# Moving the block differences of two feed-forward units from VectorE to GpSimd in a one-core transformer block

## The chip, the cores and the metric

The kernel runs on one core of a Trainium2 chip. A core has a matrix engine (TensorE, PE in the profile), VectorE (DVE), ScalarE (ACT), GpSimd (POOL) and SyncE (SP), which issues most of the DMA transfers. Each engine takes its own instructions in order, and they wait for one another through semaphores. The metric is the time of one execution on the device in microseconds (us), the median of several runs.

## What is computed

The reference is one residual block over 1024 positions of width 1024 in float32. The first half (retention, forgetting attention and their merge) ends in a residual addition. The second half is a feed-forward layer with a hidden width of 2816, and only its beginning matters here:

```python
h2 = modulate(rms_norm(x, norm2_w[l]), sh2, sc2)
ffn = (jax.nn.silu(h2 @ w_gate[l]) * (h2 @ w_up[l])) @ w_down[l]
x = x + g2[:, None, :] * ffn
```

## The kernel before

Every float32 matrix product is done as three products of parts. ScalarE rounds an operand to a high part, VectorE or GpSimd subtracts it from the operand, which gives the low part, and TensorE adds high x high, high x low and low x high. These are the matmul lines L1391, L1392 and L1393 of the profile in the feed-forward layer.

The products `h2 @ w_gate` and `h2 @ w_up` are taken with a scheme of seven products in place of eight for two by two blocks (Strassen's, in Winograd's form). `h2` lies in the tile `macc` in four blocks, named by `block_of_h(dh, th, kp)`: the half of the width, the half of the positions, and which two of the four 128-wide pieces of the half (`kp` is 0 or 1). From them seven "units" 0 to 6 are made, and each is split into a high part (`unit_hi`, ScalarE, L1895) and a low part (`lo`, VectorE, recorded under L2069) in the tile of its own, `act_q[u]`. Units 0, 3 and 5 are blocks as they are. The other four are differences, made by `block_sums(u)` (recorded under L2568), each in two instructions of 128x1024 elements, one for each `kp`:

- unit 1 is block (0,1) minus block (0,0)
- unit 4 is block (1,1) minus block (0,1)
- unit 2, the third unit, is block (1,1) minus unit 1, and is written to the tile `quad_t`
- unit 6, the seventh unit, is block (1,0) minus unit 2

VectorE works in an order written out by hand: low 0, differences 1, low 3, differences 4, low 1, differences 2, low 5, differences 6, low 4, low 2, low 6. ScalarE makes the high parts in the order 0, 3, 1, 5, 4, 2, 6. The semaphore `h_sum` counts finished differences, `h_hi` high parts, `h_lo` low parts, and `h_mda` the normalized pieces that ScalarE writes to `macc` (L1882).

TensorE multiplies the units by the weights of the first pair of gate and up columns in the order of `UNIT_RUN`: units 0 and 3, then unit 0 by the first weights of the second pair of columns, then units 1, 5, 4, 2, 6. Each is a run of twelve matmuls (four 128-deep steps of three products) into a bank of `ps`. The eighth run needs no new unit; the run that follows unit 6 belongs to the second pair. Then VectorE combines the banks (recorded under L2069 as `b_cb`, `b_fb`), ScalarE copies a bank away (`snapshot`, L1966), and the loop over the remaining pairs of columns follows, in which GpSimd makes the weights' sums (L888) and low parts (L893), ScalarE their high parts (L1838). After it come the down-projection and the last norm.

GpSimd has its weights ready up to the first sum of the second pair before the stretch begins, scales three rows of the residual (L920), and then waits until VectorE has finished all but the last low part:

```python
            pool.wait_ge(h_lo, H_ALL - 1)
            gate_up_units(1, (1,))
            for p in range(2, FT):
                gate_up_units(p)
```

Of the kernel before, what the change touches and what calls it, by code (L numbers as in the profile page):

```python
# [10 lines left out]
ALU = mybir.AluOpType  # L11
# [62 lines left out]
def hybrid_block(nc, x, c, ada_w, ada_b, norm1_w, w_in, b_f, ret_proj, fox_proj, w_out, norm2_w,  # L74
# [20 lines left out]
    with ctx:  # L95
# [3 lines left out]
        def sem(name):  # L99
            return ctx.enter_context(nc.semaphore(name))  # L100
# [188 lines left out]
        LATER_BASE = (0, 0, 0, 32, 16, 0, 0)  # L289
        s_mod = sem("s_mod")  # L290
        s_modT = sem("s_modT")
        s_causal = sem("s_causal")
        s_rowout = sem("s_rowout")
        s_amul = sem("s_amul")
# [46 lines left out]
        u_sum, u_hi, u_rdy, u_used, h_tr, h_mdd, h_mda = r_sw, r_m, r_chain, r_rot, r_hi, r_qk, r_v  # L341
        AFTER_QK = 4 * RH
        h_sum, h_hi, h_lo, x_sum = r_sc, r_st, r_sthi, r_stlo
        AFTER_ST = 2 * RH
# [109 lines left out]
        def block_of_h(dh, th, kp):  # L454

            return macc[:, 4 * th:4 * th + 4, dh * HALF + kp * 2 * P:dh * HALF + (kp + 1) * 2 * P]

        def unit_source(u, kp):

            if u == 2:  # L460
                return quad_t[:, :, kp * 2 * P:(kp + 1) * 2 * P]
            dh, th = {0: (0, 0), 1: (0, 0), 3: (1, 0), 6: (1, 0), 4: (0, 1), 5: (1, 1)}[u]
            return block_of_h(dh, th, kp)

        def by_k(rows):

            return rows.rearrange("p b (k c) -> p b k c", c=P)

        def unit_part(u, hl, kp):

            return act_q[u][:, hl, 2 * kp:2 * kp + 2, :].rearrange("p k (b c) -> p b k c", c=P)
# [11 lines left out]
        def h_op(u, kp):  # L483

            return AFTER_ST + 2 * PLACE[u] + kp + 1
# [261 lines left out]
        def _(pool):  # L747
# [134 lines left out]
            def gate_up_units(p, parts=(0, 1)):  # L882

                A = [[raw[:, p % 2, j, 4 * e:4 * e + 4, :].rearrange("p k c -> p (k c)") for e in range(2)] for j in range(2)]
                S1, S2 = wsum[:, 0], wsum[:, 1]

                def total(o, a, b, op):
                    pool.tensor_tensor(o, a, b, op).then_inc(u_sum, 1)  # L888

                def low(u, src):  # L890
                    n = Q7 * p + u
                    pool.wait_ge(u_hi, AFTER_QK + n + 1)
                    pool.tensor_tensor(wu[:, n % RING, 1, :], src, f(wu[:, n % RING, 0, :]), ALU.subtract).then_inc(u_rdy, 1)  # L893

                if 0 in parts:
                    pool.wait_ge(u_raw[p % 2], 32 * (p // 2) + 32)
                    if p > 0:
                        pool.wait_ge(u_rdy, AFTER_QK + Q7 * (p - 1) + 3)
                    total(S1, A[1][0], A[1][1], ALU.add)
                    low(0, A[0][0])  # L900
                    pool.wait_ge(u_sum, AFTER_QK + 4 * p + 1)
                    total(S2, S1, A[0][0], ALU.subtract)
                if 1 in parts:
                    low(1, S1)
                    total(A[1][0], A[0][0], A[1][0], ALU.subtract)
                    pool.wait_ge(u_sum, AFTER_QK + 4 * p + 2)
                    low(2, S2)
                    low(3, A[0][1])
                    pool.wait_ge(u_rdy, AFTER_QK + Q7 * p + 4)
                    total(A[0][1], A[0][1], S2, ALU.subtract)  # L910
                    low(4, A[1][0])
                    pool.wait_ge(u_sum, AFTER_QK + 4 * p + 4)
                    low(5, A[0][1])
                    low(6, A[1][1])
# [3 lines left out]
            for t in POOL_ROWS:  # L918
                pool.wait_ge(n_r, TT + t + 1)
                pool.tensor_scalar(macc[:, t, :], resid[:, t, :], stat[:, 3, t:t + 1], None, ALU.mult).then_inc(n_xp, 1)  # L920

            pool.wait_ge(h_lo, H_ALL - 1)
            gate_up_units(1, (1,))
            for p in range(2, FT):
# [571 lines left out]
        def _(act):  # L1496
# [389 lines left out]
            def unit_hi(u):  # L1886

                for kp in range(2):
                    if u in (0, 3):
                        act.wait_ge(h_mdd, AFTER_QK + 4 * (u // 3) + 2 * kp + 2)  # L1890
                    elif u == 5:
                        act.wait_ge(h_mda, AFTER_QK + 4 + 2 * kp + 2)
                    else:
                        act.wait_ge(h_sum, AFTER_ST + {1: 0, 4: 2, 2: 4, 6: 6}[u] + kp + 1)
                    act.activation(unit_part(u, 0, kp), by_k(unit_source(u, kp)), ACT.Copy).then_inc(h_hi, 1)  # L1895

            unit_hi(0)
            for d in range(4):
                mod_block(d)
            unit_hi(3)  # L1900
            weight_hi(8)
            weight_hi(9)
# [3 lines left out]
            for u in (1, 5, 4, 2, 6):  # L1906
                unit_hi(u)
# [156 lines left out]
        def _(dve):  # L2064
# [6 lines left out]
            def lo(dst_lo, value, dst_hi):  # L2071

                return tt(dst_lo, value, f(dst_hi), ALU.subtract)
# [477 lines left out]
            def block_sums(u):  # L2551

                for kp in range(2):
                    if u == 1:
                        dve.wait_ge(h_mda, AFTER_QK + 2 * kp + 2)
                        dve.wait_ge(h_lo, h_op(0, kp))
                        a, b = block_of_h(0, 1, kp), block_of_h(0, 0, kp)
                    elif u == 4:
                        dve.wait_ge(h_mda, AFTER_QK + 4 + 2 * kp + 2)
                        dve.wait_ge(h_sum, AFTER_ST + kp + 1)  # L2560
                        a, b = block_of_h(1, 1, kp), block_of_h(0, 1, kp)
                    elif u == 2:
                        a, b = block_of_h(1, 1, kp), unit_source(1, kp)
                    else:
                        dve.wait_ge(h_lo, h_op(3, kp))
                        dve.wait_ge(h_sum, AFTER_ST + 4 + kp + 1)
                        a, b = block_of_h(1, 0, kp), unit_source(2, kp)
                    dve.tensor_tensor(unit_source(u, kp), a, b, ALU.subtract).then_inc(h_sum, 1)  # L2568

            for u in UNIT_ORDER:  # L2570
                for kp in range(2):
                    dve.wait_ge(h_hi, h_op(u, kp))
                    lo(unit_part(u, 1, kp), by_k(unit_source(u, kp)), unit_part(u, 0, kp)).then_inc(h_lo, 1)
                if u == 0:
                    block_sums(1)
                elif u == 3:
                    block_sums(4)
                elif u == 1:
                    block_sums(2)
                elif u == 5:  # L2580
                    block_sums(6)

            def combine(o, a, b, op):
                tt(o, a, b, op).then_inc(c_comb, 1)
# [222 lines left out]
```

## Time and profile before

| | before |
|---|---|
| median of 3 runs | 1914.07 us (1913.51 to 1916.42) |
| the profiled execution's own time | 1914.74 us |
| its span, from the first to the last instruction | 1912.9 us |
| TensorE busy | 1850.2 us, 97% of the span |
| VectorE busy | 1095.0 us, 57% |
| ScalarE busy | 639.4 us, 33% |
| GpSimd busy | 962.1 us, 50% |

The span is that of one profiled execution. The 1.8 us between its span and its time lie ahead of the first and behind the last instruction. Busy shares are means over the whole span. An engine can be the one that others wait for in a short stretch and idle in the next, so a change in one stretch is read from that stretch's rows. Times in rows of a timeline are counted from the start of the span, and the last bracket of such a row tells how long the engine stood idle before it and what ended that.

### The profile page before, as it was taken

The numbers are of one execution on the slowest core, as the hardware profiler recorded it, in microseconds if no ns is written. First come the engines' busy times: TensorE is split into PE (matmuls) and PEld (weight loads), VectorE is DVE, ScalarE is ACT, GpSimd is POOL, SyncE is SP. The second block draws the span as 40 slices with busy tenths as digits, with TensorE's granted clock in tenths as the row PEclk, the third lists the DMA queues.
The fourth block names the chain that finished last, engine by engine and source line by source line (L and its number), as shares of the span: only waits on it lengthen the run. The fifth ranks groups of instructions, "written<-read, shape, count | busy, mean of one in ns | idle before, by whom it ended". The sixth has DMA issues, their size and how long they took to land.

```text
span 1912.9 us, 24108 instructions
## 1 busy us (share of the span) xinstructions
PE 1850.2 (97%) x8706; PEld 1535.2 (80%) x8706; DVE 1095.0 (57%) x1644; ACT 639.4 (33%) x1155; POOL 962.1 (50%) x589
## 2 busy tenths in 40 slices
PE   4989999999999999999999999989999999999998
PEld 3878888888878788888878888777888888878887
DVE  6875354554665766565564444384555555556637
ACT  5541323233323223332231001274444444442123
POOL 1234344351777775536317546829788878800000
PEclk8999999999999999999999999999999999999999
DMA  9462111020544434222105222223444444399764
GB/s 387 179 202 40 45 30 49 24 66 15 204 158 146 164 114 154 76 72 72 43 23 198 55 65 69 76 88 100 142 150 150 164 138 158 124 382 373 294 224 173
DMA packets 177265, 257.49 MB, mean 135 GB/s; under 512 B 9209, under 2 KB 121753, under 8 KB 174881
## 3 DMA queue, kind: packets, MB, share of 16 engines
q1 hardware_dynamic: 167458, 222.75, 34.6%
q10 hardware_dynamic: 9728, 33.67, 4.9%
q8 instruction: 51, 0.84, 0.2%
q14 instruction: 28, 0.23, 0.0%
HBM read 186.89 MB, written 69.51 MB: 134 GB/s over the span
## 4 chain that ended last, share of the span: by engine, by line
PE 84%; DVE 5%; ACT 2%; issue 2%; DMA 2%; POOL 1%; ACTq 0%; DVEq 0%; POOLq 0%
PE ps L931 51%; PE ps L1391 10%; PE ps L1393 10%; PE ps L1392 10%; PE ps L1287 1%; DMA b_da<-f_units 1%; DVE b_macc L2069 1%; DVE b_probs L2389 1%; POOL b_wu L893 1%; DVE b_macc L2174 0%; PE ps L1153 0%; DVE b_probs L2408 0%; PE ps L1223 0%; DMA b_macc<-in_ada_w 0%; DVE b_pT L2069 0%
## 5 line engine op out<-in xcount | busy, mean ns | idle before, releaser
L931 PE MATMUL ps<-b_hT,b_w_split 128*128 128x512 f32 x3104 | 757.8, 395 | 0.8 <-DVE b_macc L2069 0.8
L931 PEld LDWEIGHTS ps<-b_hT,b_w_split 128*128 128x128 f32 x3104 | 569.1, 188 | 111.8 <-DVE b_macc L2069 1.2
L765 POOL TENSOR_TENSOR b_spare<-b_w_stage 1x1 f32<-1x1 f32 x80 | 19.9, 249 | 486.6 <-PE ps L931 446.8
L1391 PE MATMUL ps<-b_act_q,b_wu 128*128 128x512 f32 x616 | 240.6, 391 | 7.8 <-ACT b_snap L1966 3.5
L1393 PE MATMUL ps<-b_act_q,b_wu 128*128 128x512 f32 x616 | 240.2, 390 | 0.0
L1392 PE MATMUL ps<-b_act_q,b_wu 128*128 128x512 f32 x616 | 240.1, 390 | 0.0
L766 POOL TENSOR_SCALAR b_w_split<-b_w_stage 128x1024 fp32r<-128x1024 f32 x80 | 221.2, 2764 | 0.2
L768 POOL TENSOR_TENSOR b_w_split<-b_w_stage,b_w_split 128x1024 fp32r<-128x1024 f32 x80 | 195.4, 2443 | 6.7
L893 POOL TENSOR_TENSOR b_wu<-b_raw,b_wu 128x512 fp32r<-128x512 f32 x110 | 165.7, 1516 | 56.5 <-ACT b_wu L1838 56.3
L1391 PEld LDWEIGHTS ps<-b_act_q,b_wu 128*128 128x128 f32 x616 | 115.8, 188 | 33.9 <-issue 8.8
L2069 DVE TENSOR_TENSOR b_cb<-ps,b_snap 128x512 f32<-128x512 f32 x66 | 45.4, 687 | 166.1 <-PE ps L1393 165.4
L1393 PEld LDWEIGHTS ps<-b_act_q,b_wu 128*128 128x128 f32 x616 | 115.8, 188 | 24.2
L1392 PEld LDWEIGHTS ps<-b_act_q,b_wu 128*128 128x128 f32 x616 | 115.8, 188 | 24.0
L2069 DVE TENSOR_TENSOR b_macc<-ps,b_macc 128x512 f32<-128x512 f32 x176 | 114.3, 685 | 28.5 <-PE ps L931 28.5
L1757 ACT ACTIVATE b_probs<-b_probs,b_smax 128x128 f32<-128x128 f32 (+3 forms) x64 | 49.8, 778 | 192.9 <-DVE b_smax L2411 192.9
L1391 PE MATMUL ps<-b_db,b_da 128*128 128x512 f32 x280 | 109.0, 389 | 1.5 <-DMA b_da<-f_units 1.5
L1393 PE MATMUL ps<-b_db,b_da 128*128 128x512 f32 x280 | 108.9, 389 | 0.0
L1392 PE MATMUL ps<-b_db,b_da 128*128 128x512 f32 x280 | 108.9, 389 | 0.0
L2069 DVE TENSOR_TENSOR b_pT<-ps,b_pT 128x512 fp32r<-128x512 f32 (+1 forms) x96 | 53.3, 555 | 79.4 <-ACT b_pT L1774 79.4
L931 PE MATMUL ps<-b_kst,b_w_split 128*128 128x512 f32 x384 | 89.9, 391 | 0.0
L931 PE MATMUL ps<-b_fy,b_w_split 128*128 128x512 f32 x384 | 88.8, 390 | 0.0
L1774 ACT ACTIVATE b_pT<-ps 128x512 fp32r<-128x512 f32 (+1 forms) x96 | 46.1, 489 | 113.3 <-PE ps L1287 113.3
(241 smaller groups left out, 2954.1 us busy)
## 6 DMA issues: line engine op xcount, KB each, us to landing
f_units<-b_fu SPq DMA_DIRECT2D x70, 512.0 KB, 2.6
b_w_stage<-in_w_in SPq DMA_DIRECT2D x65, 512.0 KB, 4.0
down_units_d<-b_wd SPq DMA_DIRECT2D x66, 256.0 KB, 2.0
b_da<-f_units SPq DMA_DIRECT2D x11, 1536.0 KB, 6.2
b_dr<-down_units_d SPq DMA_DIRECT2D x14, 1024.0 KB, 9.9
b_da<-f_units SPq DMA_DIRECT2D x7, 2048.0 KB, 8.0
b_wd<-in_w_down SPq DMA_DIRECT2D x11, 1024.0 KB, 5.0
b_raw<-in_w_gate SPq DMA_DIRECT2D x22, 512.0 KB, 4.7
```

Source lines behind the costliest of these rows:

```text
L765: pool.tensor_tensor(spare[0:1, :], src[0:1, 0:1], src[0:1, 0:1], ALU.add)
L766: pool.tensor_scalar(hi, src, 1.0, None, ALU.mult).then_inc(w_hi[slot], 1)
L768: pool.tensor_tensor(lo, src, f(hi), ALU.subtract).then_inc(w_ready[slot], 1)
L893: pool.tensor_tensor(wu[:, n % RING, 1, :], src, f(wu[:, n % RING, 0, :]), ALU.subtract).then_inc(u_rdy, 1)
L931: return pe.matmul(o, l, r, start=start, stop=stop)
L1287: last = pe.transpose(ps[:, 4 + n % 2, blk(t - 4 * g)], probs[:, at:at + P], ident)
L1391: pe.matmul(o, l[0], r[0], start=begin and at == 0, stop=False, skip_group_check=go_on)
L1392: pe.matmul(o, l[0], r[1], start=False, stop=False, skip_group_check=go_on)
L1393: return pe.matmul(o, l[1], r[0], start=False, stop=at == end, skip_group_check=go_on)
L1757: act.activation(p, p, ACT.Exp, bias=smax[:, 1, t:t + 1], accum_out=smax[:, 2, t:t + 1]).then_inc(a_e, 1)
L1774: act.activation(pT2[:, n % 3, 0, c0:], ps[:, 4 + n % 2, c0:], ACT.Copy).then_inc(a_pthi, 1)
L2069: return dve.tensor_tensor(o, a, b, op)
```

## The change

The four instructions that make the differences of units 2 and 6 leave VectorE's queue. GpSimd gets them, between its scaled rows and its wait for VectorE's low parts, and counts them on a new semaphore `h_psum`. ScalarE's high parts of units 2 and 6 wait for that semaphore; those of units 1 and 4 wait for `h_sum` as before. The order of the rest is the same.

```diff
@@ sems
+        h_psum = sem("h_psum")
@@ gpsimd
                 pool.tensor_scalar(macc[:, t, :], resid[:, t, :], stat[:, 3, t:t + 1], None, ALU.mult).then_inc(n_xp, 1)
 
+            for kp in range(2):
+                pool.wait_ge(h_mda, AFTER_QK + 4 + 2 * kp + 2)
+                pool.wait_ge(h_sum, AFTER_ST + kp + 1)
+                pool.tensor_tensor(unit_source(2, kp), block_of_h(1, 1, kp), unit_source(1, kp),
+                                   ALU.subtract).then_inc(h_psum, 1)
+            for kp in range(2):
+                pool.wait_ge(h_lo, h_op(3, kp))
+                pool.wait_ge(h_psum, kp + 1)
+                pool.tensor_tensor(unit_source(6, kp), block_of_h(1, 0, kp), unit_source(2, kp),
+                                   ALU.subtract).then_inc(h_psum, 1)
             pool.wait_ge(h_lo, H_ALL - 1)
@@ scalar, unit_hi
+                    elif u in (1, 4):
+                        act.wait_ge(h_sum, AFTER_ST + {1: 0, 4: 2}[u] + kp + 1)
                     else:
-                        act.wait_ge(h_sum, AFTER_ST + {1: 0, 4: 2, 2: 4, 6: 6}[u] + kp + 1)
+                        act.wait_ge(h_psum, {2: 0, 6: 2}[u] + kp + 1)
@@ vector, block_sums
-                    elif u == 2:
-                        a, b = block_of_h(1, 1, kp), unit_source(1, kp)
-                    else:
-                        dve.wait_ge(h_lo, h_op(3, kp))
-                        dve.wait_ge(h_sum, AFTER_ST + 4 + kp + 1)
-                        a, b = block_of_h(1, 0, kp), unit_source(2, kp)
@@ vector, the loop over UNIT_ORDER
                 elif u == 3:
                     block_sums(4)
-                elif u == 1:
-                    block_sums(2)
-                elif u == 5:
-                    block_sums(6)
```

## Rows read from the trace of the kernel before

**Rows 1.** The page, busy time and share of each engine:

```profile
PE 1850.2 (97%) x8706; PEld 1535.2 (80%) x8706; DVE 1095.0 (57%) x1644; ACT 639.4 (33%) x1155; POOL 962.1 (50%) x589
```

**Rows 2.** Windows: length, then busy PE, PEld, DVE, ACT, POOL, granted clock, DMA:

```profile
1265.30:1268.60 3.30, 3.30 (x13) 2.73 (x12) 3.30 (x4) 3.24 (x6) 0.00 (x0) 0.50 0.00 0
...
1297.00:1700.00 403.00, 400.40 (x1763) 330.74 (x1764) 217.10 (x219) 180.71 (x319) 320.46 (x222) 1.00 0.46 156
```

**Rows 3.** Timeline of TensorE around the units (first matmul of runs):

```profile
1264.86 0.47 PE L1391 MATMUL ps<-b_act_q,b_wu 128*128 128x512 f32 x1 [1.70 <-DVE b_act_q L2069]
...
1273.77 0.39 PE L1391 MATMUL ps<-b_act_q,b_wu 128*128 128x512 f32 x1
...
1276.49 0.39 PE L1391 MATMUL ps<-b_act_q,b_wu 128*128 128x512 f32 x1
...
1283.87 0.47 PE L1391 MATMUL ps<-b_act_q,b_wu 128*128 128x512 f32 x1 [1.54 <-DVE b_act_q L2069]
...
1292.12 0.39 PE L1391 MATMUL ps<-b_act_q,b_wu 128*128 128x512 f32 x1
...
1297.53 0.47 PE L1391 MATMUL ps<-b_act_q,b_wu 128*128 128x512 f32 x1 [2.54 <-ACT b_snap L1966]
```

**Rows 4.** Timeline of VectorE, differences (L2568) and low parts (L2069):

```profile
1269.81 2.57 DVE L2568 TENSOR_TENSOR b_macc<-b_macc 128x1024 f32<-128x1024 f32 x2 [0.56 <-ACT b_macc L1882]
...
1274.57 2.35 DVE L2568 TENSOR_TENSOR b_quad_t<-b_macc 128x1024 f32<-128x1024 f32 x2
...
1279.11 2.35 DVE L2568 TENSOR_TENSOR b_macc<-b_macc,b_quad_t 128x1024 f32<-128x1024 f32 x2
1281.38 2.35 DVE L2069 TENSOR_TENSOR b_act_q<-b_macc,b_act_q 128x1024 fp32r<-128x1024 f32 x2
...
1285.92 2.35 DVE L2069 TENSOR_TENSOR b_act_q<-b_macc,b_act_q 128x1024 fp32r<-128x1024 f32 x2
```

**Rows 5.** Timelines of GpSimd and VectorE behind the low parts:

```profile
1287.22 2.21 POOL L893 TENSOR_TENSOR b_wu<-b_wsum,b_wu 128x512 fp32r<-128x512 f32 x1 [27.75 <-DVE b_act_q L2069]
...
1294.49 1.71 POOL L893 TENSOR_TENSOR b_wu<-b_raw,b_wu 128x512 fp32r<-128x512 f32 x1
...
1293.64 3.12 DVE L2069 TENSOR_TENSOR b_cb<-b_cb,b_snap 128x512 f32<-128x512 f32 x2
...
1297.40 0.68 DVE L2069 TENSOR_TENSOR b_fb<-b_cb 128x512 f32<-128x512 f32 x1
```

**Rows 6.** GpSimd's groups by line: busy us, mean ns of one:

```profile
L768 POOL TENSOR_TENSOR b_w_split<-b_w_stage,b_w_split 128x1024 fp32r<-128x1024 f32 x80 | 195.4, 2443 | 6.7
...
L799 POOL TENSOR_TENSOR b_w_split<-b_w_stage,b_w_split 128x64 fp32r<-128x64 f32 x1 | 0.3, 322 | 0.1
```

**Rows 7.** Timelines of both engines in the first norm, wide instructions:

```profile
50.75 4.76 POOL L782 TENSOR_TENSOR b_w_split<-b_w_stage,b_w_split 128x1024 fp32r<-128x1024 f32 x2 [13.42 <-ACT b_w_split L1566]
53.47 3.11 DVE L2069 TENSOR_TENSOR b_hT<-b_macc,b_hT 128x1024 fp32r<-128x1024 f32 x1
...
81.89 2.34 DVE L2174 SCALAR_TENSOR_TENSOR b_macc<-b_resid,b_cact,b_macc 128x2048 f32<-128x2048 f32 x1
83.25 7.66 POOL L782 TENSOR_TENSOR b_w_split<-b_w_stage,b_w_split 128x1024 fp32r<-128x1024 f32 x2 [27.75 <-ACT b_w_split L1566]
84.34 4.30 DVE L2174 SCALAR_TENSOR_TENSOR b_macc<-b_macc,b_cact 128x2048 f32<-128x2048 f32 x1
```

**Rows 8.** Timelines of both engines in the loop over pairs:

```profile
1352.91 3.48 DVE L2069 TENSOR_TENSOR b_fu<-b_fb,b_fu 128x512 fp32r<-128x512 f32 x2
...
1354.09 1.74 POOL L893 TENSOR_TENSOR b_wu<-b_raw,b_wu 128x512 fp32r<-128x512 f32 x1
```

**Rows 9.** Timeline of ScalarE, last normalized piece and high parts of units 2 and 6:

```profile
1270.34 0.78 ACT L1882 ACTIVATE b_macc<-ps,b_modT,b_amul 128x512 f32<-128x512 f32 x1
...
1276.69 2.01 ACT L1895 ACTIVATE b_act_q<-b_quad_t 128x1024 fp32r<-128x1024 f32 x2
1280.36 2.20 ACT L1895 ACTIVATE b_act_q<-b_macc 128x1024 fp32r<-128x1024 f32 x2 [1.66 <-DVE b_macc L2568]
```

## The prediction

> **What bounds the kernel now.** I read the page first: TensorE is busy 97% of the span, so a change can gain only where TensorE waits, and costs wherever it makes TensorE wait more [rows 1]. Next come the windows. Behind 1297 us TensorE is busy 400.4 of 403 us at granted clock 1.00; nothing there can take up a delay, so what the stretch ahead of it gains or loses stays to the end [rows 2]. The rest is read from the stretch of the change, some 1260 to 1298 us, and there from the timelines of TensorE, VectorE, GpSimd and ScalarE.
>
> On TensorE one unit's run of twelve matmuls takes 1276.49 - 1273.77 = 2.72 us. The run that begins at 1276.49 is unit 1, then units 5, 4, 2 and 6 follow, and 1292.12 is the first run of the second pair. Two idle times matter: 1.54 us ahead of unit 4 (at 1283.87), put down to VectorE's low part, and 2.54 us at 1297.53, put down to ScalarE's snapshot [rows 3].
>
> VectorE works through the stretch without a break: from 1269.81 every two instructions start 2.27 us after the two ahead of them (1279.11, 1281.38), that is 1.14 us for one, or 1.21 from its start to its end (2.35 for two). The last low part ends at 1285.92 + 2.35 = 1288.27 [rows 4]. GpSimd stands idle for 27.75 us and starts at 1287.22, behind the last low part but one [rows 5]. So TensorE waits for VectorE, and GpSimd is free. What the change is worth hangs on whether the two can work beside each other.
>
> **Removed.** VectorE loses four instructions, the two at 1274.57 and the two at 1279.11: 4 x 1.135 = 4.54 us of a queue that is the path [rows 4].
>
> **Added on GpSimd, its length alone.** The trace has no subtraction by GpSimd on these tiles. The nearest group, 80 subtractions of 128x1024, has a mean of 2.44 us. The new ones read four runs of 256 elements, not one long run. One strided instruction is shown: 64 elements in eight runs take 0.32 us in all, so a run costs at most 0.04, four at most 0.16, and the four instructions at most 0.6 us more [rows 6]. I take no extra, since 0.32 is mostly an instruction's fixed part, and keep 0.6 for the upper end.
>
> **Added: what they do to VectorE.** This decides. In the first norm a VectorE low part of 128x1024, the same shape as here, starts at 53.47 beside two GpSimd subtractions that end at 50.75 + 4.76 = 55.51. It takes 3.11 us, not 1.21, and ends at 56.58, 1.07 behind GpSimd's end. At 81.89 VectorE is first: it ends at 84.23; its next instruction (2.34 alone) starts at 84.34, takes 4.30 and ends at 88.64; GpSimd's two take 7.66 and end at 90.91, 2.27 behind VectorE's end. From 84.23 to 88.64 are 4.41 us, one GpSimd turn of 2.27 and one VectorE turn of 2.14 [rows 7]. They don't overlap, they take turns: 2.27 for a GpSimd instruction of 1024 elements and 1.07 for a VectorE one, 3.34 for one of each. GpSimd also gets its turn between two VectorE instructions that follow each other: in the loop over pairs two low parts of 512 take 3.48 together, where one of that size alone takes 0.68, with a GpSimd instruction of 1.74 across their border [rows 5, 8].
>
> The Trainium skill ("SBUF — State Buffer", section "Who interferes with whom") says that a VectorE instruction with two inputs in SBUF contends with a GpSimd instruction that reads SBUF, that the first to issue has the shared port for its whole length and the other fully blocks. This speaks against the change, and the trace agrees, but taken word for word each turn would be the full 2.44 and 1.21, 3.65 a pair, and the loss below 4 x 0.31 = 1.2 us larger; the rows show that some of the waiting instruction's start is already done. The skill's "GPSIMD Engine Reference" (section "Instruction dispatch") gives a floor of some 2.5 cycles an element at 1.2 GHz for two inputs, by which I estimate 2.13 us for 1024 elements and a loss 1.2 us smaller; the 2.44 measured stands.
>
> **The sum on VectorE.** Both engines wake on the same piece from ScalarE. VectorE starts at 1269.81 as before and ends its first difference of unit 4 at 1269.81 + 1.21 = 1271.0; GpSimd, which woke at 1287.22, 0.09 behind the end it waited for, comes second. ScalarE's last piece is there at 1270.34 + 0.78 = 1271.1 [rows 9], so from here both always have work. Four turns of 3.34 (GpSimd then VectorE) carry VectorE through the second difference of unit 4, both low parts of unit 1 and the first of unit 5: 1271.0 + 13.4 = 1284.4. GpSimd then waits for VectorE again. Seven low parts are left, 7 x 1.135 = 7.95: the last ends at 1292.4, 4.1 us later than 1288.27. The same by the parts: four instructions less, -4.54, and four turns of 2.2 us (3.34 - 1.14) more, +8.8.
>
> Were GpSimd first at the tie, the turns would only swap: the second low part of unit 1 comes at 1283.3, not 1281.1, and the end stays within 0.1 us.
>
> **The sum on TensorE.** From a low part's end to the first matmul are 0.14 us (1281.38 + 2.35 = 1283.73, 1283.87). Unit 1's low part, done early before, is now done at 1271.0 + 3 x 3.34 + 0.05 = 1281.1, so TensorE starts it at 1281.2, not 1276.49: a new idle time of 4.7 us. Unit 5 is done at 1284.4 + 1.14 = 1285.6 and starts at 1285.7. Unit 4 (low part done at 1287.8) could start at 1288.4, unit 2 (1290.1) at 1291.1, unit 6 (1292.4) at 1293.9: none is late. The second pair's first run starts at 1285.7 + 4 x 2.72 = 1296.6, 4.5 us later than 1292.12.
>
> Behind that GpSimd's weights start 4.1 later (they wait for the last low part but one) and VectorE's combining 4.5. Before, two combining instructions, 0.68 alone, took 3.12 beside a GpSimd one of 1.71 [rows 5]: that chain, which ends in the snapshot and the run at 1297.53, is paced by GpSimd's turns and so moves by 4.1 to 4.5. I take 4.3.
>
> **Hidden edits.** ScalarE's high parts of unit 2 are ready to start when GpSimd's turns end (1273.3 and 1276.6), and ScalarE comes to them at 1276.69 anyway. Those of unit 6 start behind 1280.0 and 1283.3 and end by some 1284.4 (two took 2.01); VectorE asks for the second at 1291.2, so 6.8 us of cover, and behind them ScalarE has only the snapshots, which wait for all low parts [rows 9]. The new waits on GpSimd have only its weights queued behind them, and these wait for VectorE anyway. SyncE's loads of raw weights wait for GpSimd's low parts and move with them by 4.1; TensorE moves as much, so nobody gains or loses on them.
>
> The profiled execution took 1914.74, 0.03% above the median of 1914.07. 1914.74 + 4.3 = 1919.0 by its own time; on the median 1918.4, which is +0.22%.
>
> **Rivals.** *They work side by side* (it ends on the other side). Then VectorE's list is 4.54 shorter; unit 4 starts right behind unit 5 at 1276.49 + 2 x 2.72 = 1281.9, gaining 1.9; GpSimd's weights, 4.5 earlier, are done at 1294.49 + 1.71 - 4.5 = 1291.7, as the two combining instructions start (1293.64 - 1.9), so 3.12 becomes 1.4 and 1.7 more is gained. Sum -3.6: 1910.5. It decides as soon as a GpSimd instruction holds VectorE for less than 1.14 us, where the four removed pay for it. All overlaps in rows 7 and 8 speak against it. 0.08.
>
> *VectorE keeps its turn* while its next instruction is already queued, and GpSimd gets in only where VectorE waits: once at 1271.0, then not before the low parts of unit 4 (1281.2). Three turns follow, the second half of unit 6 is ready at about 1289 and split by ScalarE and VectorE by 1291.6, TensorE's unit 6 starts at 1291.7 in place of 1292.12 - 2.72 = 1289.4: +2.3, 1916.4. Rows 8 speak against it, though their instructions wait for ScalarE between them. 0.10.
>
> *The clock falls* in the new idle time. Before, the granted clock was 0.50 (1.2 of 2.4 GHz) from 1265.3 to 1268.6, behind idle times the last of which was 1.70 us [rows 2, 3]; 4.7 us of idleness may do the same. A stretch of 3.3 us at half speed inside unit 1 is covered: TensorE waits for unit 5 from 1283.9 to 1285.7. If units 1 and 5 both ran at half speed, unit 5 would end at 1281.2 + 4 x 2.72 = 1292.1 in place of 1288.4, 3.7 more, of which the combining gets back 1.7 because GpSimd is then out of its way: +6.3, 1920.4. The strides' 0.6 belongs here too. 0.14.
>
> **Numbers.** The turns are 0.68, the three rivals 0.08, 0.10 and 0.14. About 0.2%, 3.8 us, is what a measurement of this kernel can tell from no change. The forecast by itself spans 1918.2 to 1918.9, close above that bound (1917.9), so I give a part of it, 0.06, to "within", with the 0.10 of the kept turn. Faster 0.08, same 0.16, slower 0.76. The range goes from the kept turn, 1916.4, to the fallen clock, 1920.4, and leaves out the 0.08 below and some 0.05 above.
>
> **What would show it.** In the profile after: four GpSimd subtractions from about 1269.9 to 1283.3, of about 3.3 us each from start to end; VectorE's second difference of unit 4 and the low parts of unit 1 at about 3.3 each, the rest at 1.21; an idle TensorE of some 4.7 us at 1281, another of 1.8 at 1285.7, and none ahead of unit 4; the last low part ending at about 1292.4 and the second pair's runs 4 us later. GpSimd instructions of 2.4 and low parts of 1.21 beside each other would make the prediction wrong, and so would a TensorE that catches up behind 1297.

## The result and the profile after

The changed kernel took 1919.92 us (median of 10 runs, 1917.69 to 1921.58) against 1916.15 us for the kernel before (10 runs, 1913.51 to 1917.88): ratio 1.0021, 95% interval 1.0012 to 1.0031, some 4 us slower. The forecast was +4.3 us, ratio 1.0022. The absolute time lies 1.5 us above the forecast of 1918.4: the kernel before itself came out at 1916.15 over ten runs, 2.1 above the 1914.07 of the first three, and the change at 0.5 less than forecast.

The page's busy times hardly change: TensorE stays at 97% of a span of 1919.8 us.

```profile
PE 1856.9 (97%) x8706; PEld 1540.2 (80%) x8706; DVE 1100.2 (57%) x1640; ACT 639.1 (33%) x1155; POOL 974.9 (51%) x593
```

VectorE has four instructions less (1640, 1644 before) and is busy 5.2 us longer, although the edit takes work away from it [rows 1]. The timeline shows where. In this execution everything ahead of the change came later: VectorE's first difference of unit 4 starts at 1271.26 where it was at 1269.81 [rows 4]. I take these 1.45 us off wherever times are compared below. First VectorE:

```profile
1271.26 4.58 DVE L2575 TENSOR_TENSOR b_macc<-b_macc 128x1024 f32<-128x1024 f32 x2 [0.56 <-ACT b_macc L1893]
1275.76 13.43 DVE L2082 TENSOR_TENSOR b_act_q<-b_macc,b_act_q 128x1024 fp32r<-128x1024 f32 x6
1289.11 2.35 DVE L2082 TENSOR_TENSOR b_act_q<-b_quad_t,b_act_q 128x1024 fp32r<-128x1024 f32 x2
1291.38 2.35 DVE L2082 TENSOR_TENSOR b_act_q<-b_macc,b_act_q 128x1024 fp32r<-128x1024 f32 x2
...
1300.04 2.38 DVE L2082 TENSOR_TENSOR b_cb<-b_cb,b_snap 128x512 f32<-128x512 f32 x2
```

The two differences of unit 4 take 4.58 us where they took 2.57. The six low parts of units 1, 5 and 4 take 13.43 where six at 1.14 would take 6.9. The two pairs behind them are back at 2.35. The last low part ends at 1291.38 + 2.35 = 1293.73, less 1.45 is 1292.3; it was 1288.27 [rows 4]. GpSimd:

```profile
1271.31 6.80 POOL L926 TENSOR_TENSOR b_quad_t<-b_macc 128x1024 f32<-128x1024 f32 x2 [10.40 <-ACT b_macc L1893]
1278.06 6.63 POOL L931 TENSOR_TENSOR b_macc<-b_macc,b_quad_t 128x1024 f32<-128x1024 f32 x2
1292.67 2.21 POOL L894 TENSOR_TENSOR b_wu<-b_wsum,b_wu 128x512 fp32r<-128x512 f32 x1 [7.98 <-DVE b_act_q L2082]
```

Four subtractions take 13.4 us from the first start to the last end, 3.35 each, where the group of that size has a mean of 2.44 [rows 6]. GpSimd was second at the tie, 1271.31 against 1271.26. In narrower windows the timelines show single instructions, here one of each engine:

```profile
1274.71 3.40 POOL L926 TENSOR_TENSOR b_quad_t<-b_macc 128x1024 f32<-128x1024 f32 x1
...
1275.76 3.43 DVE L2082 TENSOR_TENSOR b_act_q<-b_macc,b_act_q 128x1024 fp32r<-128x1024 f32 x1
```

VectorE's starts 1.05 us behind GpSimd's and ends 1.08 behind its end. Read in this way, VectorE's slow instructions are the second difference of unit 4 (3.24 us), both low parts of unit 1 (3.43 and 3.37) and the first of unit 5 (3.38), the four of the forecast; the next takes 1.21. The first low part of the weights starts at 1292.67, less 1.45 is 1291.2, 4.0 us later than 1287.22 [rows 5]. TensorE, the first matmuls of units 1 and 5, of the second pair's first run and of the run behind the snapshot:

```profile
1282.62 0.76 PE L1402 MATMUL ps<-b_act_q,b_wu 128*128 128x512 f32 x1 [4.49 <-DVE b_act_q L2082]
...
1287.62 0.40 PE L1402 MATMUL ps<-b_act_q,b_wu 128*128 128x512 f32 x1
...
1298.52 0.39 PE L1402 MATMUL ps<-b_act_q,b_wu 128*128 128x512 f32 x1
...
1303.20 0.47 PE L1402 MATMUL ps<-b_act_q,b_wu 128*128 128x512 f32 x1 [1.80 <-ACT b_snap L1979]
```

Without the 1.45 us these are 1281.2, 1286.2, 1297.1 and 1301.75, where 1281.2, 1285.7, 1296.6 and 1297.53 + 4.1 to 4.5 were forecast. The new idle time is 4.49 us; that ahead of unit 4 is gone. ScalarE's high parts of units 2 and 6:

```profile
1278.14 1.99 ACT L1908 ACTIVATE b_act_q<-b_quad_t 128x1024 fp32r<-128x1024 f32 x2
1281.42 1.06 ACT L1908 ACTIVATE b_act_q<-b_macc 128x1024 fp32r<-128x1024 f32 x1 [1.30 <-POOL b_macc L931]
1284.73 1.06 ACT L1908 ACTIVATE b_act_q<-b_macc 128x1024 fp32r<-128x1024 f32 x1 [2.25 <-POOL b_macc L931]
```

ScalarE waits for GpSimd twice, 1.30 and 2.25 us, and is done at 1285.8. VectorE needs the second half of unit 6 only at some 1292.5 (1291.38 + 1.14): these waits cost nothing. The windows, with the columns of [rows 2]:

```profile
1280.50:1287.30 6.80, 4.67 (x11) 3.73 (x12) 6.80 (x4) 2.11 (x2) 4.20 (x2) 0.50 0.00 0
...
1304.40:1307.70 3.30, 3.30 (x9) 2.53 (x8) 0.00 (x0) 0.18 (x1) 3.30 (x3) 0.50 0.01 2
1307.80:1700.00 392.20, 390.38 (x1720) 322.36 (x1719) 209.46 (x211) 175.91 (x312) 316.40 (x220) 1.00 0.45 153
```

The granted clock was 0.50 from 1280.5 to 1287.3, at the new idle time, and again from 1304.4 to 1307.7. Behind that TensorE is busy 390.4 of 392.2 us. The prediction's "nothing there can take up a delay" is not quite so: one wait of TensorE for GpSimd lies behind 1297, and it shrinks from 1.15 to 0.40 us, which gives back half of what the second stretch at the lower clock costs. The kernel before, then the changed one:

```profile
1317.97 0.47 PE L1391 MATMUL ps<-b_act_q,b_wu 128*128 128x512 f32 x1 [1.15 <-POOL b_wu L893]
...
1307.47 0.54 PE L1402 MATMUL ps<-b_act_q,b_wu 128*128 128x512 f32 x1
...
1324.54 0.47 PE L1402 MATMUL ps<-b_act_q,b_wu 128*128 128x512 f32 x1 [0.40 <-POOL b_wu L894]
```

The run behind the snapshot takes 1307.47 - 1303.20 = 4.27 us, where it took 1300.34 - 1297.53 = 2.81 in the kernel before. At the wait for GpSimd this execution is 1324.54 - 1.45 - 1317.97 = 5.1 us late, 4.2 of it from ahead of 1303.2.

### The profile page after: what moved, and what is told of

It is laid out like the page before. It is cut to its first block, busy times and chain, and to the rows that moved or that the text cites. A ratio compares the mean times of both kernels' runs of the same rounds, so it can differ in the third digit from the quotient of the medians.

```text
span 1919.8 us, 24110 instructions
## 1 busy us (share of the span) xinstructions
PE 1856.9 (97%) x8706; PEld 1540.2 (80%) x8706; DVE 1100.2 (57%) x1640; ACT 639.1 (33%) x1155; POOL 974.9 (51%) x593
## 4 chain that ended last, share of the span: by engine, by line
PE 83%; DVE 5%; POOL 2%; issue 2%; ACT 2%; DMA 2%; ACTq 0%; DVEq 0%; POOLq 0%
PE ps L942 51%; PE ps L1402 10%; PE ps L1404 10%; PE ps L1403 10%; PE ps L1298 2%; DMA b_da<-f_units 1%; POOL b_wu L894 1%; DVE b_macc L2082 1%; DVE b_act_q L2082 0%; DVE b_macc L2187 0%; DVE b_probs L2402 0%; POOL b_wsum L889 0%; PE ps L1164 0%; DVE b_probs L2421 0%; DMA b_macc<-in_ada_w 0%
```

## The experiments

The theory: GpSimd's subtractions and VectorE's subtractions with both inputs in SBUF take turns. The rivals: what costs is that others wait for GpSimd's longer instructions, not the turns; or any GpSimd work beside VectorE costs; or the clock that falls in the new idle time. Ratios are to the kernel before, timed on the same chip.

### GpSimd writes and doesn't read

```diff
-pool.tensor_tensor(unit_source(2, kp), block_of_h(1, 1, kp), unit_source(1, kp), ALU.subtract).then_inc(h_psum, 1)
+for again in range(3):
+    pool.wait_ge(h_psum, 3 * kp + again)
+    pool.memset(unit_source(2, kp), 0.0).then_inc(h_psum, 1)
...
```

The same for unit 6, with ScalarE waiting for the third memset of each piece.

> The changed kernel with each of GpSimd's four subtractions replaced by three memsets of the same 128x1024 piece, one behind the other, under the same waits (units 2 and 6 are therefore zeros). One memset of that size took 0.96 us in the kernel before, so three take some 3 us, more than the 2.4 us of a subtraction, but they read nothing. Turn-taking over SBUF reads: VectorE's low parts beside them stay at 1.21 us, the last one ends some 4.5 us earlier than in the kernel before, no idle TensorE ahead of units 1 and 5, and the time is 3 to 4 us below the kernel before (ratio about 0.998). Rival, any GpSimd work beside VectorE costs VectorE a turn, read or not: low parts of 3 us or more and a time 4 to 6 us above the kernel before. Rival, it is GpSimd's length and what waits for it that costs: as slow as the changed kernel, 3 to 5 us above the kernel before, with low parts of 1.21 us.

Measured: 1912.71 us (11 runs) against 1916.28 (25 runs), ratio 0.9978, interval 0.9969 to 0.9987: 3.6 us faster by the medians. VectorE and, behind the "...", GpSimd:

```profile
1275.29 6.90 DVE L2083 TENSOR_TENSOR b_act_q<-b_macc,b_act_q 128x1024 fp32r<-128x1024 f32 x6
...
1294.63 1.29 DVE L2083 TENSOR_TENSOR b_cb<-b_cb,b_snap 128x512 f32<-128x512 f32 x2
...
1272.83 6.11 POOL L928 MEMSET b_quad_t<- 128x1024 f32 x6 [10.37 <-ACT b_macc L1894]
1279.06 6.09 POOL L933 MEMSET b_macc<- 128x1024 f32 x6
```

GpSimd is at work from 1272.8 to 1285.2, 3.05 us a piece and nearly as long in all as in the changed kernel, and under the same waits. Yet the six low parts take 6.90 us, not 13.43. So neither the time that GpSimd works nor what waits for it is the cost, and not any work of GpSimd: memsets read nothing, subtractions do. This also agrees with the Trainium skill ("SBUF — State Buffer", section "Who interferes with whom"), by which VectorE with two inputs in SBUF contends with a GpSimd instruction that reads SBUF and not with one that only writes.

The last low part ended 3.2 us earlier than in the kernel before and not 4.5 as expected. It waited 0.69 us for ScalarE, which waited for the memsets, and then took 1.77 us, not 1.21, beside GpSimd's weights, which do read:

```profile
1286.28 1.77 DVE L2083 TENSOR_TENSOR b_act_q<-b_macc,b_act_q 128x1024 fp32r<-128x1024 f32 x1 [0.69 <-ACT b_act_q L1909]
```

The other half of the theory, that both of VectorE's inputs lie in SBUF, shows in the changed kernel behind the units, where GpSimd works without a break from 1292.67 on:

```profile
1298.72 0.69 DVE L2082 TENSOR_TENSOR b_fb<-ps,b_cb 128x512 f32<-128x512 f32 x1 [1.30 <-PE ps L1404]
...
1298.73 1.29 POOL L889 TENSOR_TENSOR b_raw<-b_raw,b_wsum 128x512 f32<-128x512 f32 x1
```

With one input in `ps`, TensorE's result banks outside SBUF, the combining instruction takes 0.69 us beside GpSimd's, as one alone does (0.68 [rows 5]). The two with both inputs in SBUF, a little behind it at 1300.04, take 2.38.

### Neither engine makes the differences

```diff
-            for kp in range(2):
-                pool.wait_ge(h_mda, AFTER_QK + 4 + 2 * kp + 2)
...
-            dh, th = {0: (0, 0), 1: (0, 0), 3: (1, 0), 6: (1, 0), 4: (0, 1), 5: (1, 1)}[u]
+            dh, th = {0: (0, 0), 1: (0, 0), 3: (1, 0), 6: (1, 0), 4: (0, 1), 5: (1, 1), 2: (1, 1)}[u]
```

> The changed kernel with the four differences of units 2 and 6 left out on both engines: ScalarE and VectorE split blocks (1,1) and (1,0) as they are. It shows what the four instructions cost VectorE, with nothing put on GpSimd. From the rows of the kernel before: VectorE's queue 4.5 us shorter, unit 4 on TensorE 1.9 us earlier, GpSimd's weights 4.5 us earlier and out of the way of the two combining instructions (1.7 us): 3 to 4 us below the kernel before. If the removed instructions were not on the path: no difference.

Measured: 1911.68 us (9 runs), ratio 0.9975, interval 0.9965 to 0.9985, 4.6 us faster by the medians. On VectorE:

```profile
1270.54 2.56 DVE L2561 TENSOR_TENSOR b_macc<-b_macc 128x1024 f32<-128x1024 f32 x2 [0.56 <-ACT b_macc L1881]
1273.02 11.43 DVE L2068 TENSOR_TENSOR b_act_q<-b_macc,b_act_q 128x1024 fp32r<-128x1024 f32 x10
```

From the first difference of unit 4 to the end of the last low part are 1284.45 - 1270.54 = 13.9 us, against 1288.27 - 1269.81 = 18.5 in the kernel before [rows 4] and 1293.73 - 1271.26 = 22.5 in the changed one. So the four instructions were on the path: on VectorE the change takes away 4.5 us and puts back 8.6. On TensorE the run behind the snapshot starts 3.8 us earlier than before, within the 3 to 4 us that were expected; the 4.6 us of the medians is a little more, and the interval, 2.9 to 6.7 us, holds both.

### Four subtractions that nobody needs

On the kernel before, with a spare tile and VectorE's work untouched:

```diff
...
+            for i in range(4):
+                pool.wait_ge(h_mda, AFTER_QK + 4 + 2 * (i % 2) + 2)
+                pool.wait_ge(h_sum, AFTER_ST + i % 2 + 1)
+                pool.wait_ge(h_psum, i)
+                pool.tensor_tensor(extra[:, :, :], block_of_h(1, 1, i % 2), unit_source(1, i % 2),
+                                   ALU.subtract).then_inc(h_psum, 1)
             pool.wait_ge(h_lo, H_ALL - 1)
...
```

> The kernel before with four more GpSimd subtractions of 128x1024 in the place where the change puts its own; they write a spare tile that nobody reads, and VectorE keeps all its work. Turn-taking: each costs VectorE 2.2 us (a turn of 2.27 and one of 1.07 in place of 1.14), the last low part ends some 8.8 us later, and the time is 8 to 9 us above the kernel before (ratio about 1.0045); the stretches of 3.3 us move to the differences of units 4 and low parts of unit 1 as in the changed kernel. If the changed kernel is slower because ScalarE or VectorE wait for GpSimd's results: no difference, since nobody waits for these.

Measured: 1925.92 us (5 runs), ratio 1.0048, interval 1.0034 to 1.0061: 9.6 us slower by the medians, 9.2 by the ratio. VectorE, then GpSimd:

```profile
1270.78 4.58 DVE L2579 TENSOR_TENSOR b_macc<-b_macc 128x1024 f32<-128x1024 f32 x2 [0.37 <-ACT b_macc L1892]
1275.28 6.67 DVE L2080 TENSOR_TENSOR b_act_q<-b_macc,b_act_q 128x1024 fp32r<-128x1024 f32 x2
1281.87 4.52 DVE L2579 TENSOR_TENSOR b_quad_t<-b_macc 128x1024 f32<-128x1024 f32 x2
...
1295.40 2.35 DVE L2080 TENSOR_TENSOR b_act_q<-b_macc,b_act_q 128x1024 fp32r<-128x1024 f32 x2
...
1270.83 3.44 POOL L930 TENSOR_TENSOR b_extra<-b_macc 128x1024 f32<-128x1024 f32 x1 [10.21 <-ACT b_macc L1892]
1274.44 3.14 POOL L930 TENSOR_TENSOR b_extra<-b_macc 128x1024 f32<-128x1024 f32 x1 [0.17 <-POOL b_extra L930]
```

Only ScalarE's first snapshot waits for these subtractions, and they are done 13 us ahead of it. The last low part ends at 1297.75, 27.0 us behind the start of the first difference of unit 4 against 18.5 before: 8.5 for four turns, 2.1 each, and TensorE's run behind the snapshot comes as much later. So the turns cost this by themselves, with nobody held up by a result. The rest of the difference in time, some 1 us, is within the interval (6.5 to 11.7 us) and is not placed.

### Unit 6 alone on GpSimd

```diff
-                pool.wait_ge(h_psum, kp + 1)
+                pool.wait_ge(h_sum, AFTER_ST + 4 + kp + 1)
                 pool.tensor_tensor(unit_source(6, kp), block_of_h(1, 0, kp), unit_source(2, kp),
...
+                elif u == 1:
+                    block_sums(2)
```

> The changed kernel with the differences of unit 2 back on VectorE (ahead of low part 5), those of unit 6 on GpSimd. Turn-taking: two turns of 2.2 us more, two instructions less (2.27): the last low part ends 2.1 us later than in the kernel before, unit 1 isn't delayed, unit 5 starts some 4.4 us later, the second pair's first run 2.5 us: 2 to 2.5 us above the kernel before (ratio about 1.0012), half of the whole change. If only the delay of unit 1 (4.7 us of idle TensorE) is what costs: no slower than the kernel before.

Measured: 1919.28 us (11 runs), ratio 1.0016, interval 1.0007 to 1.0025: 3 us slower, a little above the 2 to 2.5 us that were expected. Timelines of VectorE, GpSimd and TensorE (first matmul of units 5 and 4):

```profile
1278.29 8.98 DVE L2077 TENSOR_TENSOR b_act_q<-b_macc,b_act_q 128x1024 fp32r<-128x1024 f32 x4
...
1277.38 6.54 POOL L926 TENSOR_TENSOR b_macc<-b_macc,b_quad_t 128x1024 f32<-128x1024 f32 x2 [16.28 <-DVE b_quad_t L2572]
...
1285.15 0.77 PE L1397 MATMUL ps<-b_act_q,b_wu 128*128 128x512 f32 x1 [4.11 <-DVE b_act_q L2077]
...
1290.41 0.63 PE L1397 MATMUL ps<-b_act_q,b_wu 128*128 128x512 f32 x1
```

The low parts of units 5 and 4 take 8.98 us and not 4.6: two turns, 4.4 us, the forecast's 2.2 each. Unit 1 is not late here and the kernel is slower all the same, so it is not unit 1's place alone that costs. What went beyond the expectation is unit 5's run, 1290.41 - 1285.15 = 5.3 us where a run takes 2.72. The window says why:

```profile
1284.50:1291.30 6.80, 6.15 (x15) 4.83 (x16) 6.80 (x7) 0.51 (x1) 0.54 (x1) 0.50 0.00 0
```

The clock was at its lower level (1.2 of 2.4 GHz) behind the idle time of 4.11 us, and here no later low part covers the slow run.

### Filling the new idle time

On the changed kernel, ahead of unit 1's wait:

```diff
+                if n == 1:
+                    for k in range(KT // 2):
+                        gate_up_part(1, 1, 0, k)
                 pe.wait_ge(h_lo, h_op(u, 1))
```

> The changed kernel with twelve more matmuls on TensorE in the new idle time ahead of unit 1: unit 1's weights by unit 0, into unit 1's bank, which unit 1's own run then overwrites. In the changed kernel's profile the granted clock was 0.50 from 1280.5 to 1287.3, behind the idle time, and unit 1's run took 4.5 us in place of 2.7, so that unit 5 started 0.5 us behind its low part. If the idle time brings the clock down: the clock stays at 1.00, unit 1's run takes 2.7 us and unit 5 starts 0.5 us earlier, but the turns of VectorE are the same and the time is 0 to 1.5 us below the changed kernel, still 3 to 4 us above the kernel before. If the clock were the main cost: no slower than the kernel before. If it falls for another reason: the same clock and time as the changed kernel.

Measured: 1919.81 us (11 runs), ratio 1.0018, interval 1.0009 to 1.0027, as slow as the changed kernel. The first matmuls of units 1 and 5, VectorE's first difference of unit 4, and the window:

```profile
1282.02 0.50 PE L1402 MATMUL ps<-b_act_q,b_wu 128*128 128x512 f32 x1 [3.09 <-DVE b_act_q L2085]
...
1286.57 0.47 PE L1402 MATMUL ps<-b_act_q,b_wu 128*128 128x512 f32 x1
...
1270.74 4.58 DVE L2578 TENSOR_TENSOR b_macc<-b_macc 128x1024 f32<-128x1024 f32 x2 [0.37 <-ACT b_macc L1896]
...
1282.90:1286.30 3.40, 3.40 (x10) 2.48 (x8) 3.40 (x2) 1.06 (x1) 1.30 (x1) 0.50 0.00 0
```

The fill was too short: 3.09 us of idleness were left, and the clock still fell. The expectation that it stays up was wrong. (It also gives unit 1's run in the changed kernel as 4.5 us; that run took 5.0.) But the stretch at the lower clock is 3.4 us here, not 6.8, and its cost is gone: unit 5 starts 1286.57 - 1270.74 = 15.8 us behind VectorE's first difference of unit 4, right behind its low part, and 16.4 us (1287.62 - 1271.26) in the changed kernel. The time is the same, so the clock at the new idle time is not what makes the changed kernel slower.

### Looking for a version that is faster than both

Five kernels, all on the kernel before, try to take out other places where the engines meet. The first puts VectorE's differences of unit 6 behind low part 2:

```diff
-                elif u == 5:
+                elif u == 2:
                     block_sums(6)
```

> The kernel before with VectorE's differences of unit 6 behind low part 2 in place of ahead of low part 4; all stays on VectorE. The queue is as long as before and the last low part ends at the same time, but unit 4 no longer waits: in the times of the kernel before it starts at 1281.9 (1283.87 before), unit 2 at 1284.7, unit 6 at 1288.4 behind its low part, the second pair's first run at 1291.1, 1.0 us earlier. 1.0 to 1.4 us below the kernel before (ratio about 0.9994), too little to be told from no change by itself. If VectorE's order doesn't matter because its total sets the end: no gain.

Measured: 1914.85 us (11 runs) against 1916.60 (33 runs), ratio 0.9993, interval 0.9984 to 1.0002. As expected in size, and as expected not to be told from no change. TensorE's unit 6 is now the one that waits, 0.75 us:

```profile
1289.01 0.47 PE L1391 MATMUL ps<-b_act_q,b_wu 128*128 128x512 f32 x1 [0.75 <-DVE b_act_q L2069]
```

The second holds GpSimd's weights back while VectorE combines; the third has both edits:

```diff
                     low(3, A[0][1])
+                    if p == 1:
+                        pool.wait_ge(c_comb, 7)
```

> The kernel before with GpSimd's rest of the second pair's weights (from its fifth sum on) waiting until VectorE has done the two combining instructions that read SBUF alone. Turn-taking: these two take 1.3 us together in place of 3.12, the run behind the snapshot starts 1.8 us earlier, and GpSimd's two held instructions fall into a time in which it stood idle for 2.3 us: 1.8 us below the kernel before (ratio about 0.9991). If the two don't take turns or GpSimd becomes late for TensorE: no gain, or a loss of up to 2 us with TensorE waiting for GpSimd's low parts.

> The two edits on the kernel before together: differences of unit 6 behind low part 2, and GpSimd's rest of the second pair's weights behind the two combining instructions. The first run behind the snapshot 2.5 us earlier than before: 2 to 3 us below the kernel before (ratio about 0.9987), some 6 us below the changed kernel.

Measured: 1916.79 us, ratio 1.0000, interval 0.9991 to 1.0009, and 1916.46 us, ratio 1.0001, interval 0.9992 to 1.0010 (11 runs each). Both expectations were wrong in the time. The mechanism is there: in the second kernel the two combining instructions take 1.29 us, not 3.12 [rows 5]. But the gain is given back some 20 us later, where TensorE waits 2.80 us for GpSimd's low part and waited 1.15 before:

```profile
1296.11 1.29 DVE L2071 TENSOR_TENSOR b_cb<-b_cb,b_snap 128x512 f32<-128x512 f32 x2
...
1297.49 1.79 POOL L888 TENSOR_TENSOR b_raw<-b_raw,b_wsum 128x512 f32<-128x512 f32 x1 [1.86 <-DVE b_cb L2071]
...
1320.31 0.77 PE L1393 MATMUL ps<-b_act_q,b_wu 128*128 128x512 f32 x1 [2.80 <-POOL b_wu L893]
```

So GpSimd's queue, once started, sets that run. Behind this wait the granted clock was 0.50 from 1319.9 to 1323.2, which cost 1.4 us more (a run of 4.21 us in place of 2.85), and the third kernel shows the same. The last two kernels therefore start it earlier, by moving two of ScalarE's high parts ahead of a silu, alone and with the first edit:

```diff
             weight_hi(11)
+            weight_hi(12)
+            weight_hi(13)
             silu(1, 6, 0)
...
```

> The kernel before with ScalarE's high parts of the last two weights of the second pair ahead of its second silu, not behind its second snapshot. In the kernel before GpSimd stood idle for 2.33 us for them (at 1298.54) and then worked without a break until TensorE waited 1.15 us for it at 1317.97. If GpSimd's queue is what sets that run: GpSimd 2.3 us earlier, no wait of TensorE there, 1 to 1.3 us below the kernel before (ratio about 0.9994), too little to be told from no change by itself. If not: no difference.

> The kernel before with both edits that keep GpSimd and VectorE out of each other's way: the differences of unit 6 on VectorE behind low part 2, and ScalarE's high parts of the last two weights of the second pair ahead of its second silu. The run behind the snapshot 1.0 to 1.4 us earlier and no wait of TensorE for GpSimd at 1317: 2 to 2.6 us below the kernel before (ratio 0.9987 to 0.999), 6 us below the changed kernel. If the one gain is given back in the other's wait, as when GpSimd's instructions were held: no difference to the kernel before.

Measured: 1915.77 us, ratio 0.9998, interval 0.9989 to 1.0007, and 1915.90 us, ratio 1.0002, interval 0.9992 to 1.0011 (11 runs each, against 1915.56 in 21). No gain. In the first of them GpSimd no longer waits at that place, but it works beside VectorE there, and waits for ScalarE a little later:

```profile
1295.89 5.08 POOL L893 TENSOR_TENSOR b_wu<-b_raw,b_wu 128x512 fp32r<-128x512 f32 x3
1300.92 1.73 POOL L888 TENSOR_TENSOR b_wsum<-b_raw 128x512 f32<-128x512 f32 x1
1304.67 1.30 POOL L893 TENSOR_TENSOR b_wu<-b_raw,b_wu 128x512 fp32r<-128x512 f32 x1 [2.01 <-ACT b_wu L1838]
```

Three low parts take 5.08 us in place of 3.8, and the idle time of 2.33 us that the expectation names comes back as 2.01. In the profiles of both, and of the first of the five, the clock also fell at the end of the wait for the snapshot or right behind it, and the run there took 4.3 to 4.4 us in place of 2.81. These 1.5 us are as much as the first and the fourth kernel were to gain, and no run takes the two causes apart, so it stays open how much GpSimd's queue and how much the clock takes back. None of the five is shown to be faster than the kernel before.

## Why the prediction was right

**The turns.** Forecast: 3.34 us for a GpSimd and a VectorE instruction of 1024 elements. Measured: 13.4 us for four of GpSimd, 3.35 each, and 2.1 to 2.2 us that each costs VectorE. They fell on the four VectorE instructions that the forecast names. That the cost comes with GpSimd's reading, and not with the time that it works, the waits for it or its presence, is shown by the memsets, by the four useless subtractions and by unit 6 alone.

**Removed and added on VectorE.** Forecast -4.54 and +8.8, the last low part 4.1 us later. Measured -4.5 (no differences at all), +8.5 (the useless four), and 4.0 us later in the changed kernel.

**TensorE.** Units 1, the second pair's first run and the run behind the snapshot came 4.7, 4.95 and 4.2 us later; forecast were 4.7, 4.5 and 4.1 to 4.5. Unit 5 came 0.5 us later than forecast: its place was set by unit 1's run at the lower clock, 1287.62 - 1282.62 = 5.0 us, and not by its low part; so the second idle time of the forecast, 1.8 us at 1285.7, isn't there. The combining instructions took 2.38 us where they took 3.12 [rows 5], which gave 0.7 back, as the prediction had it for a fallen clock. The two, +0.5 and -0.7, are not in the forecast's sum, and that they nearly cancel is luck; they are small beside the turns.

**Hidden edits.** ScalarE's waits and the new semaphore cost nothing, as forecast.

**The rivals.** Side by side would have been -3.6; the memsets, which do work side by side, gave -3.6, though VectorE gained 3.2 us there and not the 4.54 of that rival, so the equal figure is partly chance. VectorE kept no turn: GpSimd got one ahead of each of four VectorE instructions in a row, three of them low parts that stood ready behind one another. The clock did fall, as the third rival had it, but it ran mostly under the cover that the prediction named, and cost 0.5 us at unit 5. A second low stretch, at 1304.4, is not in the profile of the kernel before and not in the prediction. Three of the kernels without the change, that with unit 6's differences later and the two with early high parts, show one at a like place (from 1297.2, 1298.8 and 1299.9), and the kernel with unit 6 alone on GpSimd shows none there, so I don't put it down to the change. In the profiled execution it adds 0.9 us to the delay of 4.2, as shown above. How often it comes, and so how much of the 3.8 us between the medians it is, is open.

## What to carry to other kernels

An idle engine's time is not free: ask whether its instructions and those beside it both read SBUF. Here a subtraction moved from VectorE to an idle GpSimd cost VectorE 2.2 us while it saved 1.14, because both engines' instructions read SBUF and took turns; the trace of before already showed it, in instructions of other stages that took two and a half times as long beside GpSimd. Price such a move from a row where the two engines meet, not from the instruction's own duration. And where a queue moves, look at what it is late for next: holding GpSimd back by 2 us gained 1.8 us at one wait and lost it again, 1.65 at another wait 20 us later and more to the clock behind it.

## What the runs showed that was not expected

The granted clock fell behind an idle time of 3.09 us as it did behind those of 4.11 and 4.49, and stayed at the lower level for 3.4, 6.8 and 6.8 us. Twelve matmuls ahead of it didn't prevent it. The idle time's length alone doesn't tell: the clock also fell behind 1.80 us in the changed kernel (at 1304.4), and stayed up behind 2.54 in the kernel before (at 1297.53). The same kernel's time is also less even than three runs suggest: 25 runs of the kernel before lay between 1913.17 and 1919.89 us, 0.35%. With some ten runs of each new kernel the interval is 0.09% to either side, so gains of 0.05 to 0.1% like those looked for above can't be told from none.
